# The late modulation pieces weighed for one batch column instead of two equal ones

## The chip, the cores and the metric

The kernel runs on all 8 cores of one Trainium2 chip, the same program on each with other data. The metric is the device time of the slowest core in microseconds (us), the median of several executions.

## What is computed

A two-layer encoder is applied to two requests with the same weights, one of 2048 tokens (the sample) and one of 256 (the prompt). Each layer modulates its normalised input by a shift and a scale, and its output by a gate. These three come from a conditioning vector `c` of the request and a matrix `ada_w`:

```
cs = jax.nn.silu(c)
for i in range(DEPTH):
    mod = (cs @ ada_w[i] + ada_b[i])[:, None, :]
    shift, scale, gate = jnp.split(mod, 3, axis=-1)
    h = rms_norm(x, norm_g[i]) * (1 + scale) + shift
    ...
    out = even_layer(h, ...) if i % 2 == 0 else odd_layer(h, ...)
    x = x + gate * out
return rms_norm(x, final_g)
```

`even_layer` projects `h` to queries, keys, values and gates, then runs neighbourhood attention over a 64-wide grid on 8 heads and windowed attention on 8 more; `odd_layer` is a latent attention over all tokens.

## The kernel before

Seven cores hold the sample and one the prompt. Each computes the even layer for 2048 tokens (padded on the prompt's core), and the last stages for its own 296 tokens. The stages run one after the other, with a barrier between them: `start_stage` (normalise, transpose, the first four modulation pieces), `project_stage` (the input projection), `local_stage` (both local attentions), `output_stage`, then the stages of the second layer. Every engine has its own instruction stream in program order; semaphores are the only links between the streams.

**The projection.** Seven passes, one for each block of up to 512 weight columns, times four chunks of 512 tokens (`NCH = 4`) make 28 runs, numbered n from 0. A run has eight steps k, one per 128 input features. In step k ScalarE writes a half-precision copy `pr_x_hi` of the tokens (and `pr_w_hi` of the next pass's weights in every fourth run), VectorE the rest that it leaves, `pr_x_lo` and `pr_w_lo`, and TensorE multiplies hi by hi, hi by lo and lo by hi for each of four tiles: 12 matmuls a step (five tiles, four of them narrow, in the last pass). `RING = 3` buffers of x lie between them. In step k = 1 of run n, behind that step's hi and lo, ScalarE and VectorE take the results of run n-1 out of PSUM (`evacuate`, `lower_results`); after pass 0, runs 0 to 3, this is cut into 32 small pieces on each engine. TensorE needs the seven PSUM banks back for its next tiles.

**The late modulation.** The 12 pieces of 512 columns of `ada_w` (six for each layer) are split: four are made in `start_stage`, the other eight, i = 0 to 7, by `LateModulation` beside the projection. Piece i takes runs 3i+1, 3i+2 and 3i+3, its parts 0, 1 and 2. In parts 0 and 1 SyncE loads quarters of the piece (`late_w`) and VectorE weighs them in `weigh`: for each of the eight feature blocks kt it adds `late_w[kt]` times the column `silu_c[:, kt, b]` to `late_sums[:, b]`, for b = 0 and b = 1, one such instruction in each step k. In part 2 `gather` lets TensorE sum `late_sums` over the partitions into `late_ps[0:2]` with one fp32 matmul for each b (step `GATHER` = 1), VectorE adds the bias (`late_rows`), TensorE spreads the rows back (steps 3 and 6), and VectorE or ScalarE keeps them. SyncE may refill a quarter's buffer only when the count `weighed` says that it has been used. The column index b stands for two requests, but the host gives each core the same vector twice:

```
own = {"x": x, "c_cols": np.ascontiguousarray(np.stack([c, c], -1).reshape(KT, P, 2).transpose(1, 0, 2))}
```

At the end of the projection GpSimd scales a table of the local stage, `lc_raw` (L757). It waits for the last of three table loads, `lc_mask_inner`, which SyncE issues behind the stores of run 23.

Of the kernel before, what the change touches and what calls it, by code (L numbers as in the profile page):

```python
# [28 lines left out]
P = 128  # L29
D = 1024  # L30
KT = D // P
# [4 lines left out]
CH = 512  # L36
# [160 lines left out]
class Modulation:  # L197
# [4 lines left out]
    def __init__(self, nc, a, m, ctx):  # L202
        sb = lambda n, s: ctx.enter_context(nc.sbuf_tensor(f"mod_{n}", s, FP32))
        self.nc, self.a, self.m = nc, a, m
        self.silu_c = sb("silu_c", [P, KT, 2])
        self.pick = sb("pick", [2, 2, P])
        self.gain_cols = sb("gain_cols", [P, 2, KT, 2])
        self.unit = sb("unit", [P, 2, 2])
        self.all_ones, self.tiny = sb("all_ones", [P, P]), sb("tiny", [P, 1])

        self.x_scale, self.x_unit = sb("x_scale", [P, 1]), sb("x_unit", [P, 1])
        self.w_squares = sb("w_squares", [P, PASSES, KT])
        self.root = sb("root", [P, PASSES])
        self.w_scale, self.undo = sb("w_scale", [P, PASSES]), sb("undo", [P, PASSES])
# [49 lines left out]
class LateModulation:  # L265
# [8 lines left out]
    def allocate(self, ctx):  # L274
        nc = self.nc
        sb = lambda n, s: ctx.enter_context(nc.sbuf_tensor(f"late_{n}", s, FP32))
        sem = lambda n: ctx.enter_context(nc.semaphore(f"late_{n}"))
        self.w = sb("w", [P, 2, 2, CH])
        self.sums = sb("sums", [P, 2, CH])
        self.rows = sb("rows", [2, CH])  # L280
        self.ps = ctx.enter_context(nc.psum_tensor("late_ps", [P, CH], FP32))
        self.w_in = [sem(f"w_in{i}") for i in range(2)]
        self.bias_in = sem("bias_in")
        self.weighed, self.gathered, self.biased = sem("weighed"), sem("gathered"), sem("biased")
        self.spread, self.kept = sem("spread"), sem("kept")
# [8 lines left out]

    def load_quarter(self, sp, quarter):
        if quarter >= 2:
            sp.wait_ge(self.weighed, 4 * (quarter - 1))
        i, x = divmod(quarter, 4)
        sp.dma_start(self.w[:, x % 2], self.mod.a["ada_w"][self.NS[i]][:, 2 * x:2 * x + 2]).then_inc(self.w_in[x % 2], 16)

# [13 lines left out]

    def weigh(self, dve, n, k):
        nc, (i, part) = self.nc, self.turn(n)
        if part in (0, 1):
            done, (x, y) = 16 * i + 8 * part + k, divmod(8 * part + k, 4)
            kt, b = 2 * x + y // 2, y % 2
            if y == 0:  # L320
                dve.wait_ge(self.w_in[x % 2], 16 * (2 * i + x // 2 + 1))
            acc, w, c = self.sums[:, b], self.w[:, x % 2, y // 2], self.mod.silu_c[:, kt, b:b + 1]
            if kt == 0:
                if i >= 1:
                    dve.wait_ge(self.gathered, i)
                nc.vector.tensor_scalar(acc, w, c, None, ALU.mult).then_inc(self.weighed, 1)
            else:
                dve.wait_ge(self.weighed, done - 1)
                nc.vector.scalar_tensor_tensor(acc, w, c, acc, ALU.mult, ALU.add).then_inc(self.weighed, 1)
        if part == 2 and k == self.GATHER + 1:  # L330
            dve.wait_ge(self.bias_in, 16 * (i + 1))
            dve.wait_ge(self.gathered, i + 1)
            nc.vector.tensor_tensor(self.rows[:], self.ps[0:2], self.rows[:], ALU.add).then_inc(self.biased, 1)
        if part == 2 and self.NS[i] % PIECES < 4 and k == self.KEEP:
            dve.wait_ge(self.spread, 2 * i + 2)
            self.mod.keep_columns(self.NS[i], self.ps).then_inc(self.kept, 2)

    def gather(self, pe, n, k):
        nc, (i, part) = self.nc, self.turn(n)
        if part != 2:  # L340
            return
        columns = self.NS[i] % PIECES < 4
        if k == self.GATHER:
            pe.wait_ge(self.weighed, 2 * KT * (i + 1))
            if i >= 1:
                pe.wait_ge(self.kept, 2 * i)
            for b in range(2):
                last = nc.tensor.matmul(self.ps[0:2], self.mod.unit[:, b], self.sums[:, b], start=(b == 0), stop=(b == 1))
            last.then_inc(self.gathered, 1)
        if k == self.SPREAD:  # L350
            pe.wait_ge(self.biased, i + 1)
            if columns:
                self.mod.spread_columns(self.ps, self.rows).then_inc(self.spread, 2)
            else:
                nc.tensor.matmul(self.ps[:], self.mod.pick[:, 0], self.rows[:], start=True, stop=True).then_inc(self.spread, 1)
        if k == self.SPREAD2 and not columns:
            pe.wait_ge(self.kept, 2 * i + 1)
            nc.tensor.matmul(self.ps[:], self.mod.pick[:, 1], self.rows[:], start=True, stop=True).then_inc(self.spread, 1)
# [15 lines left out]
def start_stage(nc, a, m, mod, first_w):  # L374
# [19 lines left out]
    with ExitStack() as ctx:  # L394
        sb = lambda n, s: ctx.enter_context(nc.sbuf_tensor(f"st_{n}", s, FP32))
# [3 lines left out]
        w = sb("mod_w", [P, RING, KT, CH])  # L399
# [4 lines left out]
        x = sb("x", [P, XR, 4, D])  # L404
# [8 lines left out]
        silu_done, const_done = sem("silu"), sem("const")  # L413
# [35 lines left out]
        @block.scalar  # L449
        def _(act):  # L450
            def squares(t, position):
                g, i = divmod(t, 4)
                if i == 0:
                    act.wait_ge(x_in[g % XR], 16 * (g // XR + 1))
                if t:
                    act.wait_ge(ss_done, t)
                if position > min(SQUARES_AFTER):
                    act.wait_ge(squared, sum(len(ks) for at, ks in SQUARES_AFTER.items() if at < position))
                nc.scalar.activation(junk[:], x[:, g % XR, i], ACT.Square, accum_out=ss[:, t:t + 1]).then_inc(ss_done, 1)
                act.wait_ge(ss_done, t + 1)  # L460
                nc.scalar.activation(rms[:, t:t + 1], ss[:, t:t + 1], ACT.Sqrt, bias=m.eps[:], scale=1.0 / D).then_inc(rms_done, 1)

            def first_squares(k):
                if k == 0:
                    act.wait_ge(m.first_w_in, 16)
                else:
                    act.wait_ge(squared, k)
                mod.square_of(junk[:, 0:CH], first_w[:, k], 0, k).then_inc(squared, 1)

            def evacuate(t):  # L470
                if ACT_FROM[t] < KT:
                    act.wait_ge(xT_done, t + 1)
                    nc.scalar.activation(m.hT[:, ACT_FROM[t]:KT, t * P:(t + 1) * P], tp[t % 2][:, ACT_FROM[t]:KT], ACT.Copy).then_inc(raw_act, 1)

            def first_group():
                act.wait_ge(piece_done, EARLY)
                act.wait_ge(raw_act, act_until[4])
                act.wait_ge(raw_dve, 4)
                for f in range(GAIN_DVE, KT):
                    mod.modulate(0, f)  # L480

            act.wait_ge(first_in, 16 * len(firsts))
            nc.scalar.activation(mod.silu_c[:], c_cols[:], ACT.Silu).then_inc(silu_done, 1)
            act.wait_ge(const_done, 4)
            for t in range(NT):
                for ahead in SCALED_BEFORE.get(t, ()):
                    squares(ahead, t)
                evacuate(t)
                for k in SQUARES_AFTER.get(t, ()):
                    first_squares(k)  # L490
                if t == ROOTS_AFTER:
                    act.wait_ge(totaled, 2)
                    mod.root_of(mod.x_unit[:], spread_ps[:, 0:1]).then_inc(rooted, 1)
                    mod.root_of(mod.root[:, 0:1], total_ps[:, 0:1]).then_inc(rooted, 1)
                if t == GAIN_AFTER:
                    first_group()
# [46 lines left out]
        def _(dve):  # L543
# [39 lines left out]
                for f in range(GAIN_DVE):  # L583
                    mod.modulate(0, f)

            nc.vector.memset(mod.unit[:], 0.0).then_inc(const_done, 1)
            nc.vector.memset(m.eps[:], EPS).then_inc(const_done, 1)
            nc.vector.memset(mod.all_ones[:], 1.0).then_inc(const_done, 1)
            nc.vector.memset(mod.tiny[:], TINY).then_inc(const_done, 1)
            dve.wait_ge(const_done, 4)  # L590
            dve.wait_ge(first_in, 16 * len(firsts))
            for b in range(2):
                nc.vector.tensor_scalar(mod.pick[:, b], mod.all_ones[0:2], m.ident[0:2, b:b + 1], None, ALU.mult)
                nc.vector.memset(mod.unit[:, b, b:b + 1], 1.0)
            scaled(0)
            dve.wait_ge(small_in, 16 * len(smalls))
            for t in range(NT):
# [1981 lines left out]
```

## Time and profile before

| | us |
|---|---|
| three executions | 1836.31, 1993.46, 1833.55; median 1836.31 |
| the profiled execution | 1838.48 |
| its span on the slowest core (core 2) | 1836.7 |
| spans of the eight cores | 1822.1 to 1836.7 |
| projection: first weighing to first score of the local stage, core 2 | 114.1 to 691.7 |

The profiled execution's time is that of its slowest core with 1.8 us around its span. A run named n below is one of the 28 runs of the projection; of the modulation's loads and instructions those named `late_` belong to the eight late pieces.

### The profile page before, as it was taken

The page shows a single profiled execution, that of the slowest core. Times are in us where ns is not written, and L with a number is a line of the kernel's source. Part 1 is how long each engine was busy: PE and PEld are TensorE (multiplying, and loading weights), DVE is VectorE, ACT ScalarE, POOL GpSimd, SP SyncE. Part 2 cuts the span into 40 slices and gives each one's busy share as a digit, 9 for nine tenths or more (in the row PEclk, how much of TensorE's full clock was granted, in tenths as well). Part 3 has the DMA queues.
Part 4 walks back from the last instruction along what each step waited for, and adds up shares of the span by engine and source line. Part 5 has one row for each costly group of instructions (what it writes and reads, how often), then busy time and mean ns, then how long its engine had stood idle before and what let it go on. Part 6 is the DMA issues. An engine that isn't in the chain of part 4 may idle for free. (4 is left out here: it accounts for less than half of the span.)

```text
span 1836.7 us, 30001 instructions; the slowest of 8 cores (1822.1 to 1836.7 us)
## 1 busy us (share of the span) xinstructions
PE 1658.8 (90%) x11224; PEld 1046.7 (57%) x11224; DVE 1166.8 (64%) x2597; ACT 1009.9 (55%) x2164; POOL 339.9 (19%) x267
## 2 busy tenths in 40 slices
PE   5789999999999987999999959998858599999977
PEld 2434444444444454766777748886548466666655
DVE  3566664556453557878788735555875876777734
ACT  3555444544454454777777731121655467777762
POOL 0100000000000004110322000000006635555562
PEclk9899999999999997999999979999889799999998
DMA  9332313323334337566755064442433200000001
GB/s 287 128 115 97 106 63 125 121 99 118 99 103 115 96 90 154 117 148 144 162 125 125 33 190 126 135 138 69 137 115 110 91 2 1 1 1 1 1 17 48
DMA packets 177368, 181.58 MB, mean 99 GB/s; under 512 B 94324, under 2 KB 150772, under 8 KB 172676
## 3 DMA queue, kind: packets, MB, share of 16 engines
q1 hardware_dynamic: 176486, 177.22, 34.4%
q0 software_dynamic: 736, 2.43, 0.4%
q8 instruction: 90, 1.47, 0.4%
q14 instruction: 56, 0.46, 0.1%
HBM read 134.35 MB, written 45.25 MB: 98 GB/s over the span
## 5 line engine op out<-in xcount | busy, mean ns | idle before, releaser
L868 DVE SCALAR_TENSOR_TENSOR pr_x_lo<-hT,mod_x_scale,pr_x_hi 128x512 f16<-128x512 f32 x224 | 169.6, 759 | 202.1 <-ACT pr_x_hi L826 201.3
L826 ACT ACTIVATE pr_x_hi<-hT,mod_x_scale 128x512 f16<-128x512 f32 x224 | 162.1, 735 | 199.8 <-PE pr_ps L786 199.6
L786 PE MATMUL pr_ps<-pr_x_hi,pr_w_hi 128*128 128x512 f16 x672 | 256.8, 382 | 13.2 <-DVE pr_x_lo L868 6.7
L786 PE MATMUL pr_ps<-pr_x_hi,pr_w_lo 128*128 128x512 f16 x672 | 256.4, 382 | 0.0
L786 PE MATMUL pr_ps<-pr_x_lo,pr_w_hi 128*128 128x512 f16 x672 | 256.4, 382 | 0.0
L2235 POOL TENSOR_TENSOR ml_p_lo<-ml_p_f,ml_p_hi 128x592 f16<-128x592 f32 x128 | 167.3, 1308 | 145.9 <-ACT ml_p_f L2201 145.9
L1175 DVE CUSTOM_DVE_ANT_0 lc_biased<-lc_score,lc_table,score_scale 128x385 f32<-128x385 f32 (+3 forms) x248 | 142.6, 575 | 68.7 <-PE lc_score L1092 58.4
L1092 PE MATMUL lc_score<-lc_k,lc_q 128*128 128x384 f16 (+2 forms) x768 | 162.6, 323 | 7.3 <-DVE lc_score L1206 7.1
L1151 ACT ACTIVATE lc_probs<-lc_biased,lc_top 128x385 f32<-128x385 f32 (+3 forms) x256 | 148.3, 579 | 27.0 <-DVE lc_top L1175 25.1
L1145 ACT ACTIVATE lc_probsT<-lc_probsT_ps 128x384 f32<-128x384 f32 (+1 forms) x256 | 120.1, 469 | 70.9 <-PE lc_probsT_ps L1104 68.3
L2278 DVE TENSOR_REDUCE ml_peaks<-ml_aux 128x1 f32<-128x512 f32 (+1 forms) x192 | 126.2, 684 | 46.4 <-PE ml_aux L2115 44.5
L1124 PE MATMUL lc_out<-lc_probsT,lc_v 128*64 128x64 f32 (+1 forms) x2880 | 142.8, 234 | 0.1
L1104 PE MATMUL lc_probsT_ps<-ident_sb,lc_probs 128*128 128x128 f32 (+1 forms) x720 | 125.2, 280 | 12.6 <-DVE lc_probs L1185 12.5
L1124 PEld LDWEIGHTS lc_out<-lc_probsT,lc_v 128*64 128x64 f32 (+1 forms) x2880 | 107.2, 140 | 46.2 <-issue 45.9
L1185 DVE TENSOR_SCALAR lc_probs<-lc_probs,lc_rtotal 128x384 f32<-128x384 f32 (+2 forms) x256 | 129.7, 507 | 0.1
L2198 ACT ACTIVATE ml_p_hi<-ml_scores 128x592 f16<-128x592 f32 x128 | 84.9, 663 | 73.4 <-PE ml_scores L2138 72.9
L786 PEld LDWEIGHTS pr_ps<-pr_x_hi,pr_w_hi 128*128 128x128 f16 x672 | 66.5, 99 | 101.2 <-DVE pr_x_lo L868 12.7
L1104 PEld LDWEIGHTS lc_probsT_ps<-ident_sb,lc_probs 128*128 128x128 f32 (+1 forms) x720 | 93.1, 142 | 34.0 <-DVE lc_probs L1185 17.7
L786 PEld LDWEIGHTS pr_ps<-pr_x_hi,pr_w_lo 128*128 128x128 f16 x672 | 66.1, 98 | 80.4 <-issue 2.1
L786 PEld LDWEIGHTS pr_ps<-pr_x_lo,pr_w_hi 128*128 128x128 f16 x672 | 66.1, 98 | 73.2 <-issue 1.4
L757 POOL TENSOR_SCALAR lc_raw<-lc_raw,table_scale 128x1152 f32<-128x1152 f32 x1 | 3.5, 3492 | 552.3 <-DMA lc_mask_inner<-in_mask_inner 552.3
L1321 PE MATMUL o_out<-o_w_hi,o_mix_hi 128*128 128x512 f32 x256 | 82.6, 404 | 20.5 <-DVE o_w_lo L1353 17.4
(301 smaller groups left out, 3491.6 us busy)
## 6 DMA issues: line engine op xcount, KB each, us to landing
late_w<-in_ada_w SPq DMA_DIRECT2D x32, 512.0 KB, 3.8
pr_w_raw<-in_ev_w SPq DMA_DIRECT2D x6, 2048.0 KB, 10.1
st_x<-in_x SPq DMA_DIRECT2D x4, 2048.0 KB, 23.5
st_mod_w<-in_ada_w SPq DMA_DIRECT2D x4, 2048.0 KB, 19.1
lc_v<-na_v_dram SPq DMA_DIRECT2D x64, 128.0 KB, 6.2
o_raw<-mixT SPq DMA_DIRECT2D x16, 512.0 KB, 5.1
o_x<-in_x SPq DMA_DIRECT2D x16, 512.0 KB, 3.8
x<-o_x SPq DMA_DIRECT2D x16, 512.0 KB, 3.2
```

The costliest lines, as they stand in the source:

```text
L786: last = nc.tensor.matmul(ps[e % BANKS][:, 0:width(n, f)], lhsT, rhs, start=(k == 0 and i == 0), stop=(k == KT - 1 and i == 2))
L826: nc.scalar.activation(hi, src, ACT.Copy, scale=scale).then_inc(hi_done, 1)
L868: nc.vector.scalar_tensor_tensor(lo, src, scale, hi, ALU.mult, ALU.subtract).then_inc(lo_done, 1)
L1092: last = nc.tensor.matmul(dst, lhsT, rhs, start=(x == 0), stop=(x == 2))
L1104: last = nc.tensor.transpose(probsT_ps[i % 2][0:n, j * P:(j + 1) * P], probs[:, i % (TL + 1), KEY0 + j * P:KEY0 + j * P + n], m.ident[:])
L1124: last = nc.tensor.matmul(out_ps[u.group % 2][rows, u.slot * HD:(u.slot + 1) * HD], values[0:n, rows], probsT[0:n, i % 2, j * P + h * HD:j ...
L1145: nc.scalar.activation(probsT[:, t % 2, 0:n], probsT_ps[t % 2][:, 0:n], ACT.Copy).then_inc(probsT_done, 1)
L1151: nc.scalar.activation(probs[:, i % (TL + 1), cols], biased[:, i % 3, cols], ACT.Exp, bias=top[:, i:i + 1], scale=-1.0, accum_out=total[:, ...
L1175: nc.vector.tensor_tensor_reduce(out=into, in0=scores, in1=table, scale=m.score_scale[:, int(u.window):int(u.window) + 1], scalar=3.0e38, ...
L1185: nc.vector.tensor_scalar(at, at, rtotal[:, i:i + 1], None, ALU.mult).then_inc(probs_done, 1)
L2235: nc.gpsimd.tensor_tensor(p_lo[:, u % 3], p_f[:, u % 2], p_hi[:, u % 3], ALU.subtract).then_inc(lo_done, 1)
L2278: nc.vector.reduce_max(peaks[0:n, t, c:c + 1], src[0:n], AX.X).then_inc(job_done, 1)
```

## The change

`weigh` works on b = 0 alone, in the even steps k, with one sum of 512 columns for each partition; `gather` multiplies it once, by a 128x2 block of ones, so that both rows of `late_ps` get the same sum. The counts in the waits are halved accordingly, and the helper tile `mod_unit` with its three memsets goes.

```diff
-        self.sums = sb("sums", [P, 2, CH])
+        self.sums = sb("sums", [P, CH])
...
     def load_quarter(self, sp, quarter):
         if quarter >= 2:
-            sp.wait_ge(self.weighed, 4 * (quarter - 1))
+            sp.wait_ge(self.weighed, 2 * (quarter - 1))
...
     def weigh(self, dve, n, k):
-        if part in (0, 1):
-            done, (x, y) = 16 * i + 8 * part + k, divmod(8 * part + k, 4)
-            kt, b = 2 * x + y // 2, y % 2
-            if y == 0:
+        if part in (0, 1) and k % 2 == 0:
+            kt = 4 * part + k // 2
+            done, x = KT * i + kt, kt // 2
+            if kt % 2 == 0:
                 dve.wait_ge(self.w_in[x % 2], 16 * (2 * i + x // 2 + 1))
-            acc, w, c = self.sums[:, b], self.w[:, x % 2, y // 2], self.mod.silu_c[:, kt, b:b + 1]
+            acc, w, c = self.sums[:], self.w[:, x % 2, kt % 2], self.mod.silu_c[:, kt, 0:1]
...
-                dve.wait_ge(self.weighed, done - 1)
+                dve.wait_ge(self.weighed, done)
...
         if k == self.GATHER:
-            pe.wait_ge(self.weighed, 2 * KT * (i + 1))
+            pe.wait_ge(self.weighed, KT * (i + 1))
             if i >= 1:
                 pe.wait_ge(self.kept, 2 * i)
-            for b in range(2):
-                last = nc.tensor.matmul(self.ps[0:2], self.mod.unit[:, b], self.sums[:, b], start=(b == 0), stop=(b == 1))
-            last.then_inc(self.gathered, 1)
+            nc.tensor.matmul(self.ps[0:2], self.mod.all_ones[:, 0:2], self.sums[:], start=True, stop=True).then_inc(self.gathered, 1)
```

On VectorE, from the taking out of run 1's results on (steps 1 to 3 of run 2), the order before is this. The line numbers of the changed kernel are lower by 1 to 5; `pr_result` is the taking out, `hT` the modulation of the next chunk of tokens.

```order
122 L863 SCALAR_TENSOR_TENSOR pr_result<-pr_ps,pr_result 128x64 x32
123 L329 SCALAR_TENSOR_TENSOR late_sums<-late_w,mod_silu_c,late_sums 128x512
124 L243 TENSOR_SCALAR hT<-hT,gain,shift 128x512
125 L868 SCALAR_TENSOR_TENSOR pr_x_lo<-hT,mod_x_scale,pr_x_hi 128x512
126 L329 SCALAR_TENSOR_TENSOR late_sums<-late_w,mod_silu_c,late_sums 128x512
127 L243 TENSOR_SCALAR hT<-hT,gain,shift 128x512
128 L868 SCALAR_TENSOR_TENSOR pr_x_lo<-hT,mod_x_scale,pr_x_hi 128x512
```

In the changed kernel the same place reads as follows.

```order
112 L858 SCALAR_TENSOR_TENSOR pr_result<-pr_ps,pr_result 128x64 x32
113 L242 TENSOR_SCALAR hT<-hT,gain,shift 128x512
114 L863 SCALAR_TENSOR_TENSOR pr_x_lo<-hT,mod_x_scale,pr_x_hi 128x512
115 L328 SCALAR_TENSOR_TENSOR late_sums<-late_w,mod_silu_c,late_sums 128x512
116 L242 TENSOR_SCALAR hT<-hT,gain,shift 128x512
117 L863 SCALAR_TENSOR_TENSOR pr_x_lo<-hT,mod_x_scale,pr_x_hi 128x512
```

The weighing between the taking out and the next `pr_x_lo` is gone, the one a step later stands. On TensorE nothing changes its place; the gather loses one of its two matmuls.

## Rows read from the trace of the kernel before

**Rows 1.** Windows of core 2: length, busy us (instructions) of each engine, clock, DMA.
```profile
300.00:370.00 70.00, 70.00 (x326) 31.44 (x325) 34.82 (x54) 38.26 (x66) 0.00 (x0) 1.00 0.33 108
```

**Rows 2.** The spans and granted clocks of four cores.
```profile
core 0: 1830.6 us, clock 0.955
...
core 2: 1836.7 us, clock 0.953
...
core 4: 1835.6 us, clock 0.953
...
core 6: 1829.2 us, clock 0.955
```

**Rows 3.** Tile late_sums, core 2: ns min/median/max, first and last start.
```profile
L329 DVE SCALAR_TENSOR_TENSOR late_sums<-late_w,mod_silu_c,late_sums x112: 737/744/748, 121.3 to 623.9; 128x512 f32<-128x512 f32 x112
...
L348 PE MATMUL late_ps<-late_sums,mod_unit x32: 591/592/593, 165.5 to 633.1; 128*2 128x512 f32 x32
```

**Rows 4.** Timeline, core 2: one gather on TensorE; the first weighing on VectorE.
```profile
301.44 1.88 PE L348 MATMUL late_ps<-late_sums,mod_unit 128*2 128x512 f32 x4
...
114.08 0.48 DVE L326 TENSOR_SCALAR late_sums<-late_w,mod_silu_c 128x512 f32<-128x512 f32 x1 [8.30 <-DMA late_w<-in_ada_w]
```

**Rows 5.** Timeline, core 2, run 2: VectorE after the taking out, and TensorE's pause.
```profile
143.07 0.74 DVE L329 SCALAR_TENSOR_TENSOR late_sums<-late_w,mod_silu_c,late_sums 128x512 f32<-128x512 f32 x1
143.73 0.54 DVE L243 TENSOR_SCALAR hT<-hT,gain,shift 128x512 f32<-128x512 f32 x1
...
144.99 0.39 PE L786 MATMUL pr_ps<-pr_x_hi,pr_w_hi 128*128 128x512 f16 x1 [1.52 <-DVE pr_x_lo L868]
```

**Rows 6.** Timeline, core 2, run 4: the same place.
```profile
193.20 0.47 DVE L326 TENSOR_SCALAR late_sums<-late_w,mod_silu_c 128x512 f32<-128x512 f32 x1
193.60 0.74 DVE L868 SCALAR_TENSOR_TENSOR pr_x_lo<-hT,mod_x_scale,pr_x_hi 128x512 f16<-128x512 f32 x1
...
194.40 0.39 PE L786 MATMUL pr_ps<-pr_x_hi,pr_w_hi 128*128 128x512 f16 x1 [0.79 <-DVE pr_x_lo L868]
```

**Rows 7.** Timeline, core 2, run 3: TensorE after the gather; the lo part of step 2.
```profile
167.27 0.39 PE L786 MATMUL pr_ps<-pr_x_hi,pr_w_hi 128*128 128x512 f16 x1
...
168.38 0.74 DVE L868 SCALAR_TENSOR_TENSOR pr_x_lo<-hT,mod_x_scale,pr_x_hi 128x512 f16<-128x512 f32 x1
```

**Rows 8.** Timeline, core 2, end of run 24; the last row is core 7's pause.
```profile
641.47 1.12 PE L358 MATMUL late_ps<-late_rows,mod_pick 2*128 2x512 f32 x2
...
643.86 0.75 DVE L868 SCALAR_TENSOR_TENSOR pr_x_lo<-hT,mod_x_scale,pr_x_hi 128x512 f16<-128x512 f32 x1 [2.10 <-ACT pr_x_hi L826]
644.80 3.20 DVE L868 SCALAR_TENSOR_TENSOR pr_x_lo<-hT,mod_x_scale,pr_x_hi 128x512 f16<-128x512 f32 x1 [0.19 <-ACT pr_x_hi L826]
...
644.20 3.49 POOL L757 TENSOR_SCALAR lc_raw<-lc_raw,table_scale 128x1152 f32<-128x1152 f32 x1 [552.34 <-DMA lc_mask_inner<-in_mask_inner]
...
648.66 0.23 PE L786 MATMUL pr_ps<-pr_w_hi,pr_x_hi 128*128 128x128 f16 x1 [2.52 <-DVE pr_result L863]
...
649.53 0.23 PE L786 MATMUL pr_ps<-pr_w_hi,pr_x_hi 128*128 128x128 f16 x1 [2.68 <-DVE pr_result L863]
```

**Rows 9.** Timeline of core 6 at the same place.
```profile
639.28 1.12 PE L358 MATMUL late_ps<-late_rows,mod_pick 2*128 2x512 f32 x2
...
643.81 0.69 DVE L863 SCALAR_TENSOR_TENSOR pr_result<-pr_ps,pr_result 128x512 f16<-128x512 f32 x1 [0.44 <-ACT pr_result L801]
...
642.70 3.75 POOL L757 TENSOR_SCALAR lc_raw<-lc_raw,table_scale 128x1152 f32<-128x1152 f32 x1 [552.17 <-DMA lc_mask_inner<-in_mask_inner]
...
644.56 0.23 PE L786 MATMUL pr_ps<-pr_w_hi,pr_x_hi 128*128 128x128 f16 x1 [0.60 <-DVE pr_result L863]
```

**Rows 10.** A window of core 2; the score matmuls (ns; first and last start) of cores 2, 6.
```profile
650.00:655.00 5.00, 5.00 (x43) 3.55 (x42) 2.42 (x4) 2.44 (x4) 0.00 (x0) 0.66 0.39 99
...
L1092 PE MATMUL lc_score<-lc_k,lc_q x768: 272/323/501, 691.7 to 1055.2; 128*128 128x384 f16 x84, 128*128 128x352 f16 x72, 128*128 128x256 f16 x36
...
L1092 PE MATMUL lc_score<-lc_k,lc_q x768: 272/323/501, 685.8 to 1049.7; 128*128 128x384 f16 x84, 128*128 128x352 f16 x72, 128*128 128x256 f16 x36
```

More of the change, by code:

```diff
@@ L207, in __init__ @@
         self.gain_cols = sb("gain_cols", [P, 2, KT, 2])
-        self.unit = sb("unit", [P, 2, 2])
         self.all_ones, self.tiny = sb("all_ones", [P, P]), sb("tiny", [P, 1])
@@ L483, in _ @@
             nc.scalar.activation(mod.silu_c[:], c_cols[:], ACT.Silu).then_inc(silu_done, 1)
-            act.wait_ge(const_done, 4)
+            act.wait_ge(const_done, 3)
             for t in range(NT):
@@ L584, in first_group @@
                     mod.modulate(0, f)
-            nc.vector.memset(mod.unit[:], 0.0).then_inc(const_done, 1)
             nc.vector.memset(m.eps[:], EPS).then_inc(const_done, 1)
@@ L589, in _ @@
             nc.vector.memset(mod.tiny[:], TINY).then_inc(const_done, 1)
-            dve.wait_ge(const_done, 4)
+            dve.wait_ge(const_done, 3)
             dve.wait_ge(first_in, 16 * len(firsts))
@@ L593, in _ @@
                 nc.vector.tensor_scalar(mod.pick[:, b], mod.all_ones[0:2], m.ident[0:2, b:b + 1], None, ALU.mult)
-                nc.vector.memset(mod.unit[:, b, b:b + 1], 1.0)
             scaled(0)
```

## The prediction

> **What bounds the kernel now.** I read the page first, then the windows of the projection, since all that the change touches lies there. In the middle of the projection TensorE is busy for the whole window at full clock, while VectorE works half the time [rows 1]; the window has 326 matmuls in 70 us, 0.215 us each. A microsecond of VectorE's work is free there, a microsecond of TensorE's is not. Then I listed every pause of TensorE between 117 us and the end of the projection. There are few: after the large evacuations of pass 0 [rows 5, 6], and around 646 us, where GpSimd's table scaling comes in [rows 8]. The spans of the cores came next, as the metric is the slowest core: cores 2 and 4 end last (and core 7 near them), core 0 is 6 us earlier [rows 2].
>
> **VectorE's part of the change.** Of 112 accumulating weighings [rows 3] 56 go, and 8 of the 16 first ones. By duration that is 56 x 0.744 + 8 x 0.47 = 45 us of VectorE [rows 3, 6]. Nearly all of it hides behind TensorE: in the filled windows VectorE has half its time free and TensorE never stops. What counts is where TensorE waits for a lo part with a removed weighing ahead of it. The rows name two places, both in step 1, an odd step, right behind the 32-piece taking out. In run 2 TensorE pauses 1.52 us, and the weighing ahead of that lo part occupies 143.73 - 143.07 = 0.66 us [rows 5]: 0.66 us gained. In run 4 the pause is 0.79 us and the weighing is a first one, 193.60 - 193.20 = 0.40 us [rows 6]: 0.40 us gained. Both pauses stay longer than zero, so the whole of each counts: 1.1 us together. Run 1 has the same place, but TensorE does not wait for VectorE's next lo part there; nothing is taken. The wait of the first weighing for its load, until 114.08 [rows 4], concerns b = 0, which stays.
>
> **TensorE's part.** One fp32 matmul of 512 columns goes from each of eight gathers. The trace has it as two records, 32 in all for 16 matmuls [rows 3]. Four records, a whole gather, take 1.88 us with the last one's 0.592 us seen to its end [rows 3, 4], so records start (1.88 - 0.59)/3 = 0.43 us apart, and a matmul occupies 0.86 us. Eight of them are 6.9 us on an engine that is full before and behind them. At one gather a part is given back. In run 3 it lies in the shadow of the last 32-piece taking out: TensorE's step 1 begins at 167.27 and would begin at 166.41; 12 matmuls later, at 169.00, it needs the lo part that VectorE starts at 168.38 and ends at 169.12 [rows 7], which TensorE sees some 0.05 us later. That costs 0.17 us. The other gathers have no such taking out beside them: the results of passes 1 to 6 are few large pieces. The sum at this point is 6.9 - 0.2 + 1.1 = 7.8 us, on every core.
>
> **Waits and queues.** The load of a quarter waits for the quarter two before it. Its last weighing now comes in step 2 or 6 in place of 3 or 7, one step (2.6 us) earlier, so SyncE's queue, with the stores behind the loads, is released earlier, never later. The gather's wait is met a step earlier too. The three memsets removed lie at the very start, under loads. All this I cost at nothing: a quarter is still asked for two quarters ahead of its use, and behind the first wait of 114.08 no pause of VectorE or TensorE names these loads.
>
> **The collision at 646 us.** This is where the eighth gather's 0.86 us either vanishes or brings more. Before, on core 2, GpSimd scales its table from 644.20 for 3.49 us. VectorE's lo part started at 644.80 takes 3.20 us in place of 0.75, the taking out of run 24 stands behind it, and TensorE pauses 2.52 us [rows 8]; core 7 shows the same with 2.68 us [rows 8], and core 4 too. On core 6 GpSimd runs from 642.70 to 646.45, and the taking out started at 643.81 takes its normal 0.69 us right under it; TensorE pauses only 0.60 us [rows 9]. So the lo part, which reads two tiles of SBUF, is held and the taking out, which reads PSUM and SBUF, is not. The Trainium skill says why, in "SBUF — State Buffer", section "SBUF: two separate sides": VectorE with two SBUF inputs and GpSimd share a port pair under an exclusive lock, and whichever starts first holds it for its whole instruction. Without that rule the long lo part would be an accident and the sum would stop at 7.8 us; with it, it depends on who comes first, and the rows agree.
>
> Who comes first is changed. GpSimd waits for a load that SyncE issues behind the stores of run 23, and these follow the taking out ahead of the gather of run 24. The gather then delays TensorE, ScalarE and VectorE but not that load. Against the last spreading matmul (L358 at 641.47) VectorE's two lo parts of run 25 start 2.39 and 3.33 us later, GpSimd 2.73 us [rows 8]: between them, and the second is held. On core 6 GpSimd starts 3.42 us behind its own spreading matmul, 642.70 - 639.28 [rows 9], behind both. With the gather 0.86 us shorter, core 2's GpSimd comes 2.73 + 0.86 = 3.59 us behind, past the 3.33, as on core 6. TensorE then resumes at core 6's 644.56 - 639.28 = 5.28 us in place of 648.66 - 641.47 = 7.19 us: 1.9 us more gained. Cores 4 and 7 have the same pattern.
>
> **The sum.** Core 2: 7.8 + 1.9 + 1.8 = 11.5 us, 1836.7 - 11.5 = 1825.2. Core 4, for which I take half of the clock's loss, 7.8 + 1.9 + 0.9 = 10.6, 1835.6 - 10.6 = 1825.0. On core 0 GpSimd comes ahead of both lo parts; moved by 0.86 us it falls onto the second one, so that the collision stays and it gains no more than the first sum: 1830.6 - 7.8 = 1822.8 [rows 2], below them. The slowest core would end at 1825.2, with 1.8 us around it 1827.0, which is 11.5 us under the profiled 1838.48. The median shown, 1836.31, is 2.2 us lower than the profiled execution; against it my forecast is 9.3 us less. I keep **1827.0**, since the unprofiled executions need not have had the costly collision on the slowest core.
>
> **Rivals.** *The collision stays.* If the table's load lands earlier relative to TensorE, by DMA traffic of all cores, some late core is still held: then 7.2 to 7.8 us remain, 1836.3 - 7.5 = 1829 (against the profiled time 1831). For it: the start of GpSimd against TensorE differs by 0.7 us between cores 2 and 6 alone [rows 8, 9]. *It is absorbed.* The gain comes only in the projection, and the local stage could start by a load and not by TensorE; then 1836. Against it: cores 2 and 6 start their scores 5.9 us apart [rows 10] and end 7.5 us apart [rows 2], so an early start is kept. *VectorE was the bound.* If its work counted in full, 45 us would go: 1791. The full windows of TensorE [rows 1] speak against it. *Slower.* The loads of `late_w`, released a step earlier, meet the stores of the previous run; ScalarE takes out results only when the stores of the run before have landed, so a late store would stop it, then TensorE. It needs more than 9 us over the 24 runs with such loads, 0.4 us in each, to end slower than before; at 0.6 us a run it gives 1836.3 - 7.8 + 14.4 = 1843. Against it: DMA is at 0.33 in the window [rows 1], the 32 loads are as many as before, and a store has a whole run of some 21 us or more.
>
> **Chances.** The forecast with the collision avoided 0.5; the collision stays 0.37; absorbed 0.08; slower 0.03; VectorE the bound 0.02. The range goes from 1821 (the full 11.5 us off the lowest execution shown, 1833.55, less 1 us) to 1834 (7.2 us off the profiled 1838.48, plus 3 us for how the slowest of eight cores falls). Within 2%, about what a measurement of this kernel can tell from no change, lie 1799.6 to 1873.0: all cases but one.
>
> **What would show it.** After: 56 and 8 weighings in place of 112 and 16; 16 gather records of 592 ns in place of 32, each gather about 1.0 us; the pause in run 2 near 0.86 us, that in run 4 near 0.39 us, a new one of 0.17 us in run 3; TensorE still full between; the first score on cores 2, 4 and 7 earlier by 9.7 to 11.5 us; GpSimd's L757 starting behind the second lo part of run 25 on those cores. I am wrong if the steps with fewer weighings run faster than 2.6 us, or if the load of the table moves with the gather, so that the collision is the same.

## The result and the profile after

| | before | changed |
|---|---|---|
| median of 31 executions each, us | 1836.79 | 1829.08 |
| ratio of the times, 95% interval | | 0.9958, 0.9941 to 0.9975 |
| the profiled execution, us | 1838.48 | 1830.04 |
| span of the slowest core, us | 1836.7 (core 2) | 1828.2 (core 0) |
| lowest span of a core, us | 1822.1 | 1811.9 |

The change gains 7.7 us, by the ratio's interval 4.6 to 10.8 us. Some executions of either kernel have one die at a lower clock; the ratio leaves them out and the medians do not, and without them the changed kernel's median is 1828.1. Against the forecast of 1827.0 us the time is 2.1 us higher.

The spans and clocks of four cores of the changed kernel answer to [rows 2]. Another core is the slowest.

```profile
core 0: 1828.2 us, clock 0.953
...
core 2: 1821.2 us, clock 0.954
...
core 4: 1822.1 us, clock 0.954
...
core 6: 1825.0 us, clock 0.952
```

What reads or writes the tile `late_sums` in the changed kernel, on core 0 (count, durations in ns, first and last start), answers to [rows 3].

```profile
L328 DVE SCALAR_TENSOR_TENSOR late_sums<-late_w,mod_silu_c,late_sums x56: 734/744/747, 121.0 to 615.1; 128x512 f32<-128x512 f32 x56
...
L346 PE MATMUL late_ps<-late_sums,mod_all_ones x16: 591/592/593, 165.6 to 626.1; 128*2 128x512 f32 x16
L325 DVE TENSOR_SCALAR late_sums<-late_w,mod_silu_c x8: 479/480/486, 114.1 to 577.9; 128x512 f32<-128x512 f32 x8
```

Each kind of instruction keeps its duration and comes half as often. The window in the middle of the projection, core 0 of the changed kernel, answers to [rows 1]: TensorE is as full as before, VectorE has 3.4 us less to do, and 331 matmul records fit where 326 did, though each of the window's two gathers has lost two: the projection's own go from 298 to 307.

```profile
300.00:370.00 70.00, 70.00 (x331) 32.10 (x330) 31.43 (x48) 37.25 (x64) 0.00 (x0) 1.00 0.34 114
```

TensorE's pauses in the runs 2 to 4 of the changed kernel, core 0, with one gather between them, answer to [rows 4, 5, 6]. In brackets stand the pause and what ended it.

```profile
145.08 0.39 PE L781 MATMUL pr_ps<-pr_x_hi,pr_w_hi 128*128 128x512 f16 x1 [0.85 <-DVE pr_x_lo L863]
...
164.80 0.39 PE L781 MATMUL pr_ps<-pr_x_hi,pr_w_hi 128*128 128x512 f16 x1 [0.36 <-DVE pr_result L858]
...
165.55 1.02 PE L346 MATMUL late_ps<-late_sums,mod_all_ones 128*2 128x512 f32 x2
...
189.59 0.39 PE L781 MATMUL pr_ps<-pr_x_hi,pr_w_hi 128*128 128x512 f16 x1 [0.36 <-DVE pr_result L858]
193.40 0.39 PE L781 MATMUL pr_ps<-pr_x_hi,pr_w_hi 128*128 128x512 f16 x1 [0.39 <-DVE pr_x_lo L863]
```

The two pauses are 0.67 and 0.40 us shorter, as the steps on VectorE said. The gather takes 1.02 us in place of 1.88, 0.86 less. Run 3, with its gather in the shadow of a taking out, is the place where 0.17 us was to be given back. It shows between the second and the fourth of these rows, held against the same two of the kernel before, on core 2:

```profile
164.71 0.39 PE L786 MATMUL pr_ps<-pr_x_hi,pr_w_hi 128*128 128x512 f16 x1 [0.36 <-DVE pr_result L863]
...
190.19 0.39 PE L786 MATMUL pr_ps<-pr_x_hi,pr_w_hi 128*128 128x512 f16 x1 [0.36 <-DVE pr_result L863]
```

That is 25.48 us before and 24.79 after: 0.69 less, 0.86 - 0.17.

Up to here the sum holds. The end of run 24 does not go as forecast. This is core 0 of the changed kernel, the slowest, with its last spreading matmul, VectorE's two lo parts of run 25, GpSimd's table scaling, TensorE's pause, and a window of 5 us behind it (columns as in [rows 1]).

```profile
634.47 1.12 PE L355 MATMUL late_ps<-late_rows,mod_pick 2*128 2x512 f32 x2
...
636.87 0.75 DVE L863 SCALAR_TENSOR_TENSOR pr_x_lo<-hT,mod_x_scale,pr_x_hi 128x512 f16<-128x512 f32 x1 [2.10 <-ACT pr_x_hi L821]
637.81 3.20 DVE L863 SCALAR_TENSOR_TENSOR pr_x_lo<-hT,mod_x_scale,pr_x_hi 128x512 f16<-128x512 f32 x1 [0.19 <-ACT pr_x_hi L821]
...
637.38 3.33 POOL L752 TENSOR_SCALAR lc_raw<-lc_raw,table_scale 128x1152 f32<-128x1152 f32 x1 [546.61 <-DMA lc_mask_inner<-in_mask_inner]
...
641.67 0.29 PE L781 MATMUL pr_ps<-pr_w_hi,pr_x_hi 128*128 128x128 f16 x1 [2.52 <-DVE pr_result L858]
...
641.00:646.00 5.00, 4.33 (x35) 2.96 (x36) 2.12 (x5) 3.08 (x7) 0.00 (x0) 0.66 0.39 105
```

It is the picture of core 2 before [rows 8], and here it was forecast: GpSimd 2.9 us behind the spreading matmul, the second lo part held, 2.52 us of pause and a clock of 0.66 behind it. Core 6 of the changed kernel is free: GpSimd comes 4.4 us behind, the pause is 0.60 us.

```profile
633.00 1.12 PE L355 MATMUL late_ps<-late_rows,mod_pick 2*128 2x512 f32 x2
...
637.38 3.21 POOL L752 TENSOR_SCALAR lc_raw<-lc_raw,table_scale 128x1152 f32<-128x1152 f32 x1 [546.43 <-DMA lc_mask_inner<-in_mask_inner]
...
638.28 0.23 PE L781 MATMUL pr_ps<-pr_w_hi,pr_x_hi 128*128 128x128 f16 x1 [0.60 <-DVE pr_result L858]
```

The next table puts the same stretches of all cores together, from such rows of each. "Restart" is TensorE's first matmul after its first long pause, near 115 us; the columns are us.

| | restart to last gather | last gather to last spread | last spread to TensorE's resumption, by core 0 to 7 | restart to first score, mean |
|---|---|---|---|---|
| before | 515.1 | 9.66 | 6.9 6.4 7.2 6.5 7.2 6.8 5.3 7.4 | 573.4 |
| changed | 508.1 | 8.81 | 7.2 6.1 5.8 6.0 7.5 7.5 5.3 7.1 | 565.1 |

Restart to last spread is 7.9 us shorter in the mean (the forecast was 7.8), 6.8 to 9.0 on the single cores. The third column is the collision: 5.3 us is free, 7.1 and more is the second lo part held, what lies between is the earlier one held. Cores 2, 4 and 7 were to go to 5.3. Core 2 came to 5.8 and core 7 only to 7.1, core 4 went up to 7.5, and of the others cores 0 and 5 went up. On cores 2, 4 and 7 GpSimd started 0.92, 3.27 and 2.45 us behind the spreading matmul, never behind the second lo part (3.34) as forecast. Counted from the restart their first score came 9.3, 8.6 and 10.4 us earlier, with 9.7 to 11.5 forecast.

A start ahead of both lo parts costs something too. Core 2 of the changed kernel has it:

```profile
635.12 1.12 PE L355 MATMUL late_ps<-late_rows,mod_pick 2*128 2x512 f32 x2
636.04 3.21 POOL L752 TENSOR_SCALAR lc_raw<-lc_raw,table_scale 128x1152 f32<-128x1152 f32 x1 [544.46 <-DMA lc_mask_inner<-in_mask_inner]
640.88 0.23 PE L781 MATMUL pr_ps<-pr_w_hi,pr_x_hi 128*128 128x128 f16 x1 [0.28 <-DVE pr_result L858]
```

TensorE resumes 4.84 us behind GpSimd's start, and so it does on cores 0, 1, 3 and 5 before and 1 and 3 after, whose starts lie 1.2 to 2.1 us behind the spreading matmul. By this sum a start costs time from 5.28 - 4.84 = 0.44 us on. On a core whose GpSimd starts between there and the first lo part, a gather that ends 0.86 us earlier gains nothing at this place: TensorE still resumes 4.84 us behind a start that the load sets. The forecast had no such term for cores 1, 3 and 5.

### The profile page after: what moved, and what is told of

It is laid out like the page before. It is cut to its first block and busy times, and to the rows that moved or that the text cites. A ratio compares the mean times of both kernels' runs of the same rounds, so it can differ in the third digit from the quotient of the medians.

```text
span 1828.2 us, 29902 instructions; the slowest of 8 cores (1811.9 to 1828.2 us)
## 1 busy us (share of the span) xinstructions
PE 1653.9 (90%) x11208; PEld 1043.8 (57%) x11208; DVE 1127.6 (62%) x2530; ACT 1010.1 (55%) x2164; POOL 339.3 (19%) x267
```

## The experiments

Each kernel was profiled and timed beside the kernel before. The ratio is its time to that of the kernel before, with the 95% interval. Where a recorded expectation has 565.4 us for the changed kernel's restart to first score, the rows give 565.1.

| | median us | ratio | restart to last gather | gather to spread | restart to first score |
|---|---|---|---|---|---|
| e1 one matmul, both weighings | 1827.94 | 0.9984 (0.9943 to 1.0024) | 509.6 | 8.81 | 566.4 |
| e2 two matmuls, one weighing | 1832.20 | 0.9983 (0.9968 to 0.9997) | 514.3 | 9.66 | 573.2 |
| e3 four matmuls, one weighing | 1845.16 | 1.0059 (1.0042 to 1.0076) | 526.3 | 11.37 | 584.6 |
| e4 changed kernel again | 1826.20 | 0.9967 (0.9927 to 1.0006) | 508.2 | 8.81 | 564.6 |
| e9 changed kernel, third time | 1828.94 | 0.9968 (0.9945 to 0.9991) | 508.4 | 8.81 | 565.2 |
| e5 changed, ScalarE scales | 1825.18 | 0.9960 (0.9944 to 0.9976) | 508.0 | 8.81 | 563.4 |
| e6 before, ScalarE scales | 1834.66 | 0.9999 (0.9988 to 1.0011) | 514.9 | 9.66 | 571.2 |
| e7 changed, run 1 in odd steps | 1822.53 | 0.9942 (0.9927 to 0.9958) | 507.8 | 8.81 | 564.1 |
| e10 e7 again | 1824.53 | 0.9936 (0.9921 to 0.9950) | 507.9 | 8.81 | 564.2 |
| e8 e5 and e7 together | 1823.82 | 0.9945 (0.9929 to 0.9961) | 507.8 | 8.81 | 563.3 |

The last three columns are means of the eight cores of one profile. They tell more than the times: the slowest of eight cores moves by a few us from one execution to the next.

**e1: only the gather halved.** On the kernel before:

```diff
-            for b in range(2):
-                last = nc.tensor.matmul(self.ps[0:2], self.mod.unit[:, b], self.sums[:, b], start=(b == 0), stop=(b == 1))
-            last.then_inc(self.gathered, 1)
+            nc.tensor.matmul(self.ps[0:2], self.mod.all_ones[:, 0:2], self.sums[:, 0], start=True, stop=True).then_inc(self.gathered, 1)
```

> The kernel before with one matmul in each gather (of the sum of column 0, by a block of ones) and both weighings kept, the second sum unused. Measured on every core from TensorE's restart after its first long pause (near 115 us) to the first score of the local stage, which was 573.4 us before and 565.4 us after in the mean of the cores. My theory (a matmul of the gather costs 0.86 us of a full TensorE, a weighing behind a taking out costs its own time twice): 7 gathers ahead of the last give 7 x 0.86 - 0.17 = 5.85 us of restart to last gather, where before took 514.4 to 515.9 us, so 509 to 510 us; the last gather to the last spreading matmul 8.80 us in place of 9.66. Time: before less 6.7, give or take the fall of the cores. Pauses in runs 2 and 4 stay at 1.52 and 0.79. Rival (VectorE's weighing is what mattered): less than 1 us gained.

The weighings stay and the gather's records halve (core 2):

```profile
L329 DVE SCALAR_TENSOR_TENSOR late_sums<-late_w,mod_silu_c,late_sums x112: 739/746/765, 116.2 to 613.6; 128x512 f32<-128x512 f32 x112
...
L347 PE MATMUL late_ps<-late_sums,mod_all_ones x16: 591/592/592, 161.0 to 622.0; 128*2 128x512 f32 x16
```

Restart to last spread is 518.4 us, 6.4 less than before; 6.7 had been expected. The pauses of runs 2 and 4 stay at 1.51 and 0.79 us. The time's interval is too wide to say anything by itself, but the stretch excludes the rival that the weighing was what mattered: the gather alone brings most of the gain.

**e2: only the weighing halved.** On the changed kernel, a gather of two matmuls:

```diff
-            nc.tensor.matmul(self.ps[0:2], self.mod.all_ones[:, 0:2], self.sums[:], start=True, stop=True).then_inc(self.gathered, 1)
+            for _ in range(2):
+                last = nc.tensor.matmul(self.ps[0:2], self.mod.all_ones[:, 0:2], self.sums[:], start=True, stop=True)
+            last.then_inc(self.gathered, 1)
```

> The changed kernel with two matmuls in each gather again, over the one sum, each overwriting the same two rows; the weighing stays halved. My theory: restart to last gather only 1.1 us less than before (513.3 to 514.9), gather to spread 9.66 us again, pauses in runs 2 and 4 of 0.86 and 0.39 us as in the changed kernel, and time within 1.5 us of before. Rival (VectorE's weighing is what mattered): 6 us or more gained, as in the changed kernel.

Core 2 has half the weighings and all the gather's records:

```profile
L328 DVE SCALAR_TENSOR_TENSOR late_sums<-late_w,mod_silu_c,late_sums x56: 743/747/751, 117.1 to 615.8; 128x512 f32<-128x512 f32 x56
...
L347 PE MATMUL late_ps<-late_sums,mod_all_ones x32: 591/592/593, 160.4 to 627.6; 128*2 128x512 f32 x32
```

The 45 us of VectorE's work that are gone bring 0.8 us to the last gather (1.1 expected), and 0.17% of the time, with the interval 0.03 to 0.32%. e1 and e2 together, 6.4 + 0.8 = 7.2 us, leave 0.7 us of the whole 7.9 unexplained by the two parts; the stretch to the last gather scatters by up to 1.5 us between the cores of one kernel, so this is within what it can tell, and so is the miss on the 1.1.

**e3: four matmuls in each gather,** the loop of e2 with `range(4)`.

> The changed kernel with four matmuls in each gather (each overwriting the same two rows). My theory: TensorE is full, so each matmul more costs 0.86 us: three more in eight gathers give 20.6 us over the changed kernel, less 0.17 won back in run 3, so restart to last gather 508.1 + 18.1 - 0.2 = 526 us, gather to spread 8.80 + 2.6 = 11.4 us, time near 1849 to 1850. Rival (a gather is partly hidden by a wait of TensorE for the lo parts, so that fewer matmuls only lengthen waits): clearly less than 20 us.

One gather on core 2 takes eight records:

```profile
439.56 3.60 PE L347 MATMUL late_ps<-late_sums,mod_all_ones 128*2 128x512 f32 x8
```

3.60 - 1.02 = 2.58 us are three matmuls, 0.86 each. Restart to last spread is 537.6 us, 20.7 over the changed kernel (20.5 expected), and the time 1845.2, 19 us over the changed kernel beside it (e4) and less than the 1849 to 1850 expected. TensorE has no slack there: what is added to it or taken from it goes into the path in full. Part of the miss in the time is the collision: the gather delays TensorE by 2.6 us more, the load lands after 6.6 to 8.3 us in this profile, and with both GpSimd comes between 0.9 us ahead of the last spreading matmul and 1.0 behind it, so that all cores resume after 5.3 to 5.8 us.

**e4 and e9: the changed kernel again, unchanged.**

> The changed kernel again, for a second draw of where GpSimd's table scaling falls on the eight cores. My theory now: its start against the last spreading matmul is set by the landing of a table load and scatters by more than the 0.86 us by which the change shifts it, from 0.9 to 4.4 us over the cores in the first profile (1.6 to 3.4 before), so here too several cores start between 2.4 and 3.35 us and pause 2.4 us or more, others outside, and not the same cores as in the first profile. Rival (the place is fixed for each core): cores 0, 4 and 5 again lie between 2.9 and 3.35 us, cores 1, 2 and 3 again near 1.

> The changed kernel beside e10 on one chip, to compare the two directly. The first long pause of TensorE again 3.5 to 6.3 us on the eight cores, mean near 4.8; time 7 to 9 us below the kernel before; and a third draw of the table load's landing, which again should scatter from 6 to 10 us.

TensorE's resumption behind the last spreading matmul, core 0 to 7, was 7.2 5.3 5.5 5.9 7.2 5.3 6.0 6.4 us in e4 and 5.3 5.3 6.1 7.2 7.2 7.4 5.3 7.2 us in e9. The cores with the second lo part held are 0, 4, 5, 7 in the first profile, 0, 4 in e4 and 3, 4, 5 in e9; core 7 of e9 is the worst case of the earlier one, with GpSimd 0.08 us ahead of it. The place is not fixed for a core. Core 4 is held in all three, but in e1, e7 and e10 below, where the scaling is GpSimd's too, it starts there 0.85, 1.95 and 0.94 us behind the spreading matmul, ahead of both lo parts. The source is the load that GpSimd waits for. The issue and the time to landing (us) of core 2 before, and of the cores 2 and 6 of the changed kernel's first profile:

```profile
L736 SPq DMA_DIRECT2D lc_mask_inner<-in_mask_inner x1: 448/448/448, 635.0 to 635.0; - x1
...
DMA to landing us min/median/max: 9.0/9.0/9.0
```
```profile
L731 SPq DMA_DIRECT2D lc_mask_inner<-in_mask_inner x1: 445/445/445, 629.5 to 629.5; - x1
...
DMA to landing us min/median/max: 6.3/6.3/6.3
...
L731 SPq DMA_DIRECT2D lc_mask_inner<-in_mask_inner x1: 445/445/445, 627.4 to 627.4; - x1
...
DMA to landing us min/median/max: 9.8/9.8/9.8
```

The issue stands fast against the start of the last gather, 3.1 to 3.2 us behind it before and in the changed kernel, so the shift of 0.86 us against all that follows the gather is real. But the landing takes 7.9 to 9.7 us over the cores before and 6.1 to 10.0 us in the three profiles of the changed kernel. A shift of 0.86 us in a scatter of 4 us moves no particular core out of the 0.94 us between the starts of the two lo parts, where the second is held, and brings others in from below.

**e5 and e6: the table's scaling on ScalarE,** on the changed kernel and on the kernel before:

```diff
@@ gpsimd
-            pool.wait_ge(scale_made, 4)
-            pool.wait_ge(m.bias_in, 16 * 3)
-            first_raw = m.first_tables[0]
-            nc.gpsimd.tensor_scalar(first_raw[:], first_raw[:], m.table_scale[:, 0:1], None, ALU.mult).then_inc(first_scaled, 1)
@@ scalar
             evacuate(len(RUNS) - 1)
+            act.wait_ge(scale_made, 4)
+            act.wait_ge(m.bias_in, 16 * 3)
+            first_raw = m.first_tables[0]
+            nc.scalar.activation(first_raw[:], first_raw[:], ACT.Copy, scale=m.table_scale[:, 0:1]).then_inc(first_scaled, 1)
```

> The changed kernel with the table's scaling taken from GpSimd and given to ScalarE, behind its last taking out of the projection. Theory (GpSimd's scaling and VectorE's lo parts exclude each other): the long lo part and the long pause are gone on every core; TensorE resumes 5.28 us behind the last spreading matmul, and the first score follows that matmul by 46.5 us on every core, where the two profiles of the changed kernel had 46.5 to 49.9, mean 48.1. The slowest core gains 1.5 to 3.5 us: about 1825. Rival (the lo part was long for another reason, such as the stores' or loads' traffic): cores with 7.2 us to the resumption remain. A second rival: the scaling now ends the projection later on ScalarE and gives back about 1 us.

> The kernel before with the same move of the table's scaling to ScalarE, so that the change under study can be read without the collision. Theory: restart to first score is 572.0 us on undisturbed cores (515.2 + 9.66 + 46.5 = 571.4), and e5 lies exactly 7.7 to 7.8 us below it on every core (8 x 0.86 - 0.17 + 1.06); time about 1833. Rival (the change also brings something through the later stages): the two times differ by more than 9 us.

In e5, core 2, the second lo part and the taking out behind it (0.69 us) have their plain durations, and TensorE's pause is that of the free core:

```profile
631.75 1.12 PE L355 MATMUL late_ps<-late_rows,mod_pick 2*128 2x512 f32 x2
637.02 0.23 PE L777 MATMUL pr_ps<-pr_w_hi,pr_x_hi 128*128 128x128 f16 x1 [0.60 <-DVE pr_result L858]
...
635.08 0.75 DVE L863 SCALAR_TENSOR_TENSOR pr_x_lo<-hT,mod_x_scale,pr_x_hi 128x512 f16<-128x512 f32 x1 [0.19 <-ACT pr_x_hi L817]
...
674.22 1.27 ACT L834 ACTIVATE lc_raw<-lc_raw,table_scale 128x1152 f32<-128x1152 f32 x1
```

All 16 cores of e5 and e6 resume 5.27 or 5.28 us behind the last spreading matmul, and the first score follows it by 46.5 to 46.9 us. The scaling on ScalarE ends at 675.5 us, 3.1 us ahead of the first score at 678.6, beside the wait for the last stores. So the held lo part is GpSimd's doing, shown. With the collision out of both kernels, restart to first score is 571.2 and 563.4 us: the change itself is worth 7.8 us in the mean, 7.2 to 9.0 on the single cores, where the expectation had 7.7 to 7.8 on each. The collision costs the changed kernel 1.2 to 1.8 us in the mean of its cores (564.6 to 565.2 less 563.4) and the kernel before 2.2 (573.4 less 571.2). The change thus saves 0.4 to 1.0 us of it in the mean, where 1.9 to 3.7 us had been set for cores 2, 4 and 7. In the time, neither e5 against the changed kernel nor e6 against the kernel before is distinguishable: 0.9960 beside 0.9958, and 0.9999. The gain of 1.5 to 3.5 us that e5 was expected to bring to the slowest core is not shown.

**e7, e8 and e10: the weighings of run 1 in odd steps.** VectorE waits for its first load of `late_w` ahead of the taking out of run 0 [rows 4]. In the odd steps of run 1 it would wait behind it:

```diff
-        if part in (0, 1) and k % 2 == 0:
+        if part in (0, 1) and k % 2 == int(n == 1):
```

> The changed kernel with the weighings of run 1 in the odd steps, so that VectorE waits for the first load of late_w behind the taking out of run 0's results and not ahead of it. Theory: in the kernel before, VectorE is held until 114.08 us while ScalarE has begun its pieces at 113.10 us; without that the taking out on VectorE begins about 1.7 us earlier, TensorE restarts 1 to 1.7 us earlier after its first long pause, and nothing is given back, as no other lo part has a weighing ahead of it: 1 to 1.7 us gained, near 1827. Rival (the pause is set by ScalarE's wait for the next pass's weights alone): nothing gained.

> The kernel of e7 again (weighings of run 1 in the odd steps). If the wait for the first load ahead of the taking out costs what e7's profile says, the first long pause is 1.8 to 4.5 us, mean near 3.1, and the time 1.5 to 3 us below e9. If e7's lower time was the draw of the later stages, the two are within 1 us.

> The changed kernel with both edits, the scaling on ScalarE and run 1's weighings in odd steps. They lie 500 us apart in a full TensorE's path, so they add: 3 to 5 us under the changed kernel, 11 to 13 us under the kernel before, near 1823 to 1824. Rival: the slowest of eight cores is chosen by the later stages, whose length scatters from 1134 to 1145 us, and takes back most of it: 1826 or more.

Core 3 of e7, its slowest: ScalarE's pieces begin at 112.04 us, VectorE's 1.03 us behind them, and the weighing comes after them:

```profile
112.17 0.75 DVE L863 SCALAR_TENSOR_TENSOR pr_x_lo<-hT,mod_x_scale,pr_x_hi 128x512 f16<-128x512 f32 x1 [6.69 <-ACT pr_x_hi L821]
113.07 4.29 DVE L858 SCALAR_TENSOR_TENSOR pr_result<-pr_ps,pr_result 128x64 f16<-128x64 f32 x32
117.28 0.48 DVE L325 TENSOR_SCALAR late_sums<-late_w,mod_silu_c 128x512 f32<-128x512 f32 x1
...
112.04 3.78 ACT L796 ACTIVATE pr_result<-pr_ps 128x64 f16<-128x64 f32 x32
...
114.27 0.39 PE L781 MATMUL pr_ps<-pr_x_hi,pr_w_hi 128*128 128x512 f16 x1 [3.67 <-DVE pr_result L858]
```

The first long pause of TensorE is 3.1 us in the mean of e7's cores and 2.9 in e10, against 4.8, 4.8 and 5.3 in the three profiles of the changed kernel: about 2 us less, and nothing is given back up to the last gather (507.8 and 507.9 us). e10's median is 4.4 us below e9's beside it, more than expected. Part of that is the draw: e10's cores had no collision with the second lo part, and the intervals of e9 and e10 overlap (0.9945 to 0.9991 and 0.9921 to 0.9950). So 2 us more are shown in the pause, but not in the time against the changed kernel: e7's interval overlaps that of e5 beside it as well. Against the kernel before, e7 and e10 are clear gains of 0.6%, 10.6 and 11.8 us by the ratio. e8 with both edits lies at 1823.8, where it was expected, but no lower than e7 alone: what it saves at the collision does not show in the time. e7's kernel has the lowest median here, not distinguishable from e8's, and is one line away from the change.

## Why the prediction was right or wrong

- **TensorE is the bound of the projection, VectorE's work is free.** Right. e2 takes 45 us off VectorE for 0.8 us; e3 adds 20.6 us to TensorE and gets 20.7.
- **0.86 us for each matmul of the gather.** Right: 1.88 to 1.02 us in the rows, 0.86 each in e3.
- **0.66 and 0.40 us for the two weighings behind a taking out.** Right: the pauses shrank by 0.67 and 0.40 us.
- **0.17 us given back in run 3.** Right: 25.48 to 24.79 us.
- **Waits and queues cost nothing.** Right as far as shown: no new pause of TensorE appears up to run 24, and the sum of the steps, 7.8 us, is 7.9 in the mean of the cores in the first profiles and 7.8 without the collision (e5, e6).
- **The collision at 646 us goes away on cores 2, 4 and 7.** Wrong, and this is the main step that failed. The mechanism was right: the shift of 0.86 us against the load's issue, the hold of the second lo part and its 1.9 us. What was wrong was to read the load's landing in one profile as fixed for each core. It scatters by 4 us from core to core and from profile to profile. I had set 1.9 + 1.8 us for it; the runs show 0.4 to 1.0 us in the mean of the cores. Core 0, which was to fall onto the second lo part, did so.
- **0 to 1.8 us of clock behind the long pause.** Mis-sized. I had read all that cores 2 and 6 differ by, from the resumption to the first score, as the clock. But 0.64 us of it lie in the last wait ahead of the first score, at the end of the stage, 7.08 against 6.44 us, and 1.2 us are the clock. Core 4, for which half of the clock's loss was booked, is 0.95 us slower than core 6 there and has no clock loss at all: it is all in that wait, 7.40 us. These are the first scores of the kernel before, cores 2, 4 and 6, and core 4's window behind its pause:

```profile
691.74 1.65 PE L1092 MATMUL lc_score<-lc_k,lc_q 128*128 128x256 f16 x7 [7.08 <-DVE lc_score L1206]
...
692.80 0.59 PE L1092 MATMUL lc_score<-lc_k,lc_q 128*128 128x256 f16 x2 [7.40 <-DVE lc_score L1206]
...
685.78 2.72 PE L1092 MATMUL lc_score<-lc_k,lc_q 128*128 128x256 f16 x12 [6.44 <-DVE lc_score L1206]
...
650.00:655.00 5.00, 4.07 (x42) 2.70 (x43) 2.66 (x4) 3.37 (x8) 0.00 (x0) 1.00 0.40 105
```

- **The rest of each core's span stays as it is.** Wrong. The sum put any change of it at nothing, though the range allowed 3 us. It took its gains off the spans of cores 0, 2 and 4 before. Core 0 ends at 1828.2 us in place of the 1822.8 forecast, and 4.8 us of that come from the stretch behind its first score (1139.0 us before, 1143.8 after); core 2 ends at 1821.2 in place of 1825.2, with 6.7 us less in that stretch (1145.0 and 1138.3).
- **The time.** That the forecast of 1827.0 lies near the measured time is in part luck: core 2, which was to end last, came 4.0 us below its forecast and core 0 5.4 us above. Its first rival, "the collision stays", said 1829, and 1829.08 was measured; but the interval of the ratio allows 1826.0 to 1832.2 and cannot tell the two apart. It is the profiles that show that the collision stayed.
- **Absorbed, slower, VectorE the bound.** None shows. The restart to first score is 8.3 us shorter and the time 7.7, with an interval of 4.6 to 10.8; no loss behind the first score can be seen in that.

Within the scatter, the distance from the first score to the end of the span was 1136.6 to 1145.0 us over the cores before and 1134.3 to 1145.4 after. Which core is last is decided there and at the first pause as much as by the collision. What makes that stretch vary was not tried and stays open.

## What to carry to other kernels

When one engine is full, price an edit by what it takes from that engine, to the record: here eight matmuls, 6.9 us of work, brought most of the 7.8 us, and 64 vector instructions, 45 us of work, brought about 1 us. A weighing, copy or cast put between a blocking piece of work and what a full engine needs next costs its own time, so look at the slots directly behind the taking out, and do not place the wait for a load ahead of it. A collision between engines whose start hangs on a load's landing should be counted by its chance over cores and executions, not by where it fell in one profile; doing the work on another engine took it away on all sixteen cores (e5, e6). Nor are the spans of single cores a base to subtract from, when the stretch behind the first score alone differs by 8 us and more between them.

## What the runs showed of the hardware

- VectorE reading two SBUF tiles (the lo part) is held by GpSimd's scaling, and VectorE reading PSUM and SBUF (the taking out) is not: 3.20 against 0.69 us. On core 0 of the changed kernel the held instruction ends only 0.30 us behind GpSimd (637.38 + 3.33 = 640.71, 637.81 + 3.20 = 641.01), not its whole 0.75 us.
- The one that comes first is not disturbed, and the hold works both ways. GpSimd's scaling takes 3.21 us alone; when it starts during a lo part it takes up to 3.75 [rows 9], as on core 6 before. The border is sharp. On core 5 of the changed kernel GpSimd starts 0.02 us ahead of the second lo part and holds it (resumption 7.5 us), on core 1 of e9 it starts 0.03 us behind it and comes second (resumption 5.3 us):

```profile
637.62 3.21 POOL L752 TENSOR_SCALAR lc_raw<-lc_raw,table_scale 128x1152 f32<-128x1152 f32 x1 [547.51 <-DMA lc_mask_inner<-in_mask_inner]
637.64 3.50 DVE L863 SCALAR_TENSOR_TENSOR pr_x_lo<-hT,mod_x_scale,pr_x_hi 128x512 f16<-128x512 f32 x1 [0.19 <-ACT pr_x_hi L821]
...
634.63 3.72 POOL L752 TENSOR_SCALAR lc_raw<-lc_raw,table_scale 128x1152 f32<-128x1152 f32 x1 [545.16 <-DMA lc_mask_inner<-in_mask_inner]
634.60 0.75 DVE L863 SCALAR_TENSOR_TENSOR pr_x_lo<-hT,mod_x_scale,pr_x_hi 128x512 f16<-128x512 f32 x1 [0.19 <-ACT pr_x_hi L821]
```

This agrees with the exclusive lock that the Trainium skill describes in "SBUF — State Buffer", section "SBUF: two separate sides": the one that starts first has the shared ports for its whole instruction.
- TensorE's granted clock falls behind some of the pauses of about 2.5 us and not behind others of the same length. Its mean over 5 us is 0.66 on cores 2 and 7 before (pauses of 2.52 and 2.68 us) and on core 0 after (2.52), and 0.71 on core 4 after (2.77). It is 1.00 on core 4 before (2.52) and on core 5 after (2.82). What decides it was not tried.
